# Decode attention front of a hybrid trunk step: own projections between tiles, cache blocks gathered in halves

## The chip, the cores and the metric

One Trainium2 chip, all eight cores of it. Each core runs the same program on its own inputs, with no communication between them. The metric is the device time in microseconds of the slowest core, the median over runs. The engines are named as in the profile: PE (TensorE matmul) and PEld (its weight loads), DVE (VectorE), ACT (ScalarE), POOL (GpSimd) and SP (SyncE, which here only issues DMAs).

## The reference

One inference step of one decoder layer, in float32. For a prompt of 1024 positions and for 8 decode sequences of one new token each:

```python
h = rms_norm(x, g_mix)
u_pool, c_q, c_kv, k_pe = split(h @ w_in)          # 512 | 384 | 256 | 32 columns
pool_out = window_means(u_pool, 2/4/8/16) ...      # 4 groups of 128 channels
q  = rms_norm(rope(rms_norm(c_q, g_q_a) @ w_uq))   # 8 heads, 64 + 32 wide
# decode: 8192 cached latents per sequence, reached through a page table
k  = rms_norm([ckv @ w_uk, kpe]);  p = softmax(q k);  ctx = p @ ckv;  out = ctx @ w_uv
x  = x + rms_norm([pool_out, attn_out]) @ w_o
x  = x + (silu(conv3(h2 @ w_gate)) * (h2 @ w_up)) @ w_down
```

## The kernel before

Each core takes 128 prompt rows (with a short halo) and one decode sequence. Its stages follow each other in the order in which the blocks of each engine are written out by hand: (1) the input projection and the queries; (2) the decode loop over the 8192 cached latents; (3) the latents and keys of all 1024 prompt positions; (4) prompt attention; (5) output projection and the gated MLP. Engines meet only through semaphores that the code names (`s["..."]`), and an engine does nothing out of its written order.

Stage 1. `own_part(n)` (L581 to L594) multiplies the 128-column block n of `w_in` with the normalised rows, 8 matmuls that the trace shows as 16 records. There are seven: parts 0 to 2 are the query latent `cq`, parts 3 to 6 the four pooling groups `uT`. After part 4 comes the query projection with `w_uq` (L619), then three quarters of part 5, then a small matmul `dec_done` (L624) that sums the squares of the decode query, then the rest of part 5 and part 6. From the sum, ACT makes a guess of the inverse root (L998, L999), DVE improves it by one Newton step (`newton_rsqrt`, L151 to L155) and writes the decode query `q_dec` and `q_pe` (L1301, L1302, semaphore `dec_ready`). PE then folds the query into `w_uk` (L700), and DVE splits the weights into a high and a low part (`wk_hi`, `wk_lo`).

Stage 2. The 8192 cached positions are 65 tiles of 128 (the last one is the new token). Eight tiles are one block, fetched by one indirect DMA of POOL (L458) through the page table: 128 rows of 9216 bytes, 1.18 MB. `turn(t)` transposes tile t (L663 to L665) two tiles ahead of its use and is where PE waits for the block (`gathered(c)`). ACT and DVE split the transposed tile into `c_hi` and `c_lo`; `keys(t)` is 12 matmul records at L673; ACT squares them (L1072), DVE sums them (L1334). The prompt queries are finished beside the loop: POOL squares them (`q_sq`, L464), `query_sums` on PE from t = 6 on, DVE rotates them at t = 5 and 6 (L1375, L1378), POOL makes the window sums (L468 to L474), scales `w_lat` (L477, the latent columns of `w_in`) and finishes the queries (L481 to L487, `q_ready`).

DMA order. SP issues the inputs, own parts 0 to 3, `w_uq` (1.5 MB), `q_rope`, part 4, `w_uk`, `w_ukT`, `ident`, parts 5 and 6; then it waits until block 0 has landed, and issues `w_lat` and seven constants (1.9 MB). POOL issues gather 0 when `w_uq` and `q_rope` have landed, and gathers 1 to 7 one behind the other when own part 6 has landed. Gathers 1 and 2 share one semaphore, so tile 8 waits for both; likewise 3 and 4, and 5 to 7.

Of the kernel before, what the change touches and what calls it, by code (L numbers as in the profile page):

```python
# [21 lines left out]
ALU = mybir.AluOpType  # L22
# [4 lines left out]
P = 128  # L27
D = 1024
DC = D // P
# [133 lines left out]
def build(nc, io, stack):  # L163
# [113 lines left out]
    w_own = o.place("w_own", [P, OC, DC * P])  # L277
# [30 lines left out]
        x_squared x_summed own_guessed h_ready own_done own_kept cq_squared cq_summed cq_normed  # L308
# [14 lines left out]
    own_in = [sem(f"own_in{n}") for n in range(OC)]  # L323
    slot_in = [sem(f"slot_in{n}") for n in range(max(GATHER_LOAD) + 1)]
# [6 lines left out]
    tile_of = lambda t: cache[:, t // PER, (t % PER) * RK:(t % PER + 1) * RK] if t < TILES else new_lat[:, 0:RK]  # L331
    rotary_keys = lambda t, n: cache[:, t // PER, PER * RK + t % PER * DR:PER * RK + (t % PER + n) * DR] if t < TILES else new_lat[:, RK:LAT]
# [9 lines left out]
    own_out = lambda n: bank(n + 1)[:, own_cols(n)] if n < OC - 2 else bank(OC - 1)[:, (n - OC + 2) * UW:(n - OC + 3) * UW]  # L342
# [4 lines left out]
    gathered = lambda c: (slot_in[GATHER_LOAD[c]], 16 * GATHER_LOAD.count(GATHER_LOAD[c]))  # L347
# [8 lines left out]
    def _(sp):  # L356
# [4 lines left out]
        def own_weights(n):  # L361
            c = OWN_ORDER[n]
            if n == 0:

                half = DC * P // 2
                sp.dma_start(w_own[:, c, 0:half], io["w_own"][c][:, 0:half]).then_inc(s["first_in"], 16)
                sp.dma_start(w_own[:, c, half:], io["w_own"][c][:, half:]).then_inc(own_in[n], 16)
            else:
                sp.dma_start(w_own[:, c, :], io["w_own"][c]).then_inc(own_in[n], 16)
# [1319 lines left out]
```

## Time and profile before

| | us |
|---|---|
| median of 3 runs | 409.29 |
| lowest run | 409.18 |
| the profiled execution's own time | 413.42 |
| its span on the slowest core (7) | 411.5 |
| spans of the eight cores | 401.3 to 411.5 |

| engine | busy us | share of the span |
|---|---|---|
| PE | 390.1 | 95% |
| DVE | 242.9 | 59% |
| ACT | 164.6 | 40% |
| POOL | 101.1 | 25% |

The profile is one execution; its time is 1.9 us longer than its span, and 4.1 us longer than the median of the runs. In every view, a time is counted from the first instruction of that core. PE is the busy engine in all stages but the first 47 us, and it is there that the cores differ.

### The profile page before, as it was taken

The numbers are of one execution on the slowest core, as the hardware profiler recorded it, in microseconds if no ns is written. First come the engines' busy times: TensorE is split into PE (matmuls) and PEld (weight loads), VectorE is DVE, ScalarE is ACT, GpSimd is POOL, SyncE is SP. The second block draws the span as 40 slices with busy tenths as digits, with TensorE's granted clock in tenths as the row PEclk, the third lists the DMA queues.
The fourth block names the chain that finished last, engine by engine and source line by source line (L and its number), as shares of the span: only waits on it lengthen the run. The fifth ranks groups of instructions, "written<-read, shape, count | busy, mean of one in ns | idle before, by whom it ended". The sixth has DMA issues, their size and how long they took to land.

```text
span 411.5 us, 8361 instructions; the slowest of 8 cores (401.3 to 411.5 us)
## 1 busy us (share of the span) xinstructions
PE 390.1 (95%) x3250; PEld 365.2 (89%) x3250; DVE 242.9 (59%) x612; ACT 164.6 (40%) x449; POOL 101.1 (25%) x123
## 2 busy tenths in 40 slices
PE   5785899999999999999999898999999999999996
PEld 5785799999999999999698465599999999999996
DVE  2411485665777676699977146626588888882000
ACT  3101357646877776585348354442211111110000
POOL 2006710293141123275612123312011011110000
PEclk9969599999999999999999999999999999999999
DMA  7988995008123200630000009969889887668910
GB/s 189 337 282 266 328 331 184 2 0 211 36 87 107 83 2 0 189 121 1 21 0 2 0 4 288 321 222 312 293 279 294 275 302 249 189 210 247 312 36 19
DMA packets 15129, 68.19 MB, mean 166 GB/s; under 512 B 2017, under 2 KB 3793, under 8 KB 10993
## 3 DMA queue, kind: packets, MB, share of 16 engines
q1 hardware_dynamic: 13762, 58.01, 44.7%
q0 software_dynamic: 1328, 9.65, 7.0%
q8 instruction: 26, 0.43, 0.4%
q14 instruction: 13, 0.11, 0.1%
HBM read 66.87 MB, written 0.78 MB: 164 GB/s over the span
## 4 chain that ended last, share of the span: by engine, by line
PE 84%; issue 7%; DMA 3%; POOL 2%; SPq 1%; DVE 1%; ACT 1%; POOLq 0%; DVEq 0%
PE banks L673 23%; PE banks L952 10%; PE banks L986 10%; PE banks L960 10%; PE banks L872 4%; DMA w_own<-in_w_own 3%; PE banks L817 3%; PE banks L741 2%; PE banks L742 2%; PE banks L831 2%; PE banks L745 2%; PE banks L664 2%; PE banks L772 2%; PE banks L665 2%; POOL probs L547 2%
## 5 line engine op out<-in xcount | busy, mean ns | idle before, releaser
L673 PE MATMUL banks<-wk_hi,c_hi 128*128 128x260 f32 x260 | 58.6, 307 | 0.5 <-DVE q_rot L1330 0.5
L673 PE MATMUL banks<-wk_hi,c_lo 128*128 128x260 f32 x260 | 53.0, 286 | 0.0
L673 PE MATMUL banks<-wk_lo,c_hi 128*128 128x260 f32 x260 | 52.8, 285 | 0.0
L1334 DVE TENSOR_REDUCE d_ss<-sq_d 128x8 f32<-128x512 f32 x65 | 44.4, 682 | 4.2 <-ACT sq_d L1072 1.8
L952 PE MATMUL banks<-h2T,ring 128*128 128x131 f32 x352 | 43.4, 275 | 0.4 <-DVE x1T L1519 0.4
L960 PE MATMUL banks<-h2T,ring 128*128 128x129 f32 x352 | 42.9, 275 | 0.0
L1318 DVE TENSOR_TENSOR c_lo<-banks,c_hi 128x256 fp32r<-128x256 f32 x65 | 27.3, 421 | 24.9 <-ACT c_hi L1051 24.8
L952 PEld LDWEIGHTS banks<-h2T,ring 128*128 128x128 f32 x352 | 41.4, 190 | 0.6 <-DVE x1T L1519 0.6
L673 PEld LDWEIGHTS banks<-wk_hi,c_hi 128*128 128x128 f32 x260 | 40.3, 192 | 1.0 <-DVE q_rot L1330 0.9
L960 PEld LDWEIGHTS banks<-h2T,ring 128*128 128x128 f32 x352 | 41.0, 191 | 0.0
L673 PEld LDWEIGHTS banks<-wk_lo,c_hi 128*128 128x128 f32 x260 | 40.8, 192 | 0.0
L673 PEld LDWEIGHTS banks<-wk_hi,c_lo 128*128 128x128 f32 x260 | 40.5, 190 | 0.0
L1072 ACT ACTIVATE sq_d<-banks 128x512 f32<-128x512 f32 x65 | 38.9, 599 | 1.9 <-PE banks L673 1.9
L986 PE MATMUL banks<-gT,ring 128*128 128x129 f32 x352 | 39.5, 274 | 0.0
L986 PEld LDWEIGHTS banks<-gT,ring 128*128 128x128 f32 x352 | 39.4, 191 | 0.0
L1051 ACT ACTIVATE c_hi<-banks 128x256 fp32r<-128x256 f32 x65 | 24.8, 384 | 25.3 <-PE banks L665 25.2
L1241 ACT ACTIVATE sig<-acc 128x129 f32<-128x129 f32 x22 | 6.9, 312 | 62.7 <-DVE acc L1542 62.7
L573 POOL TENSOR_TENSOR normed<-acc,ffn_root 128x129 f32<-128x129 f32 x22 | 9.1, 412 | 73.2 <-DVE acc L1542 73.2
L516 POOL TENSOR_TENSOR x_lo<-xT,x_hi 128x1024 fp32r<-128x1024 f32 x8 | 19.7, 2478 | 21.0 <-ACT x_hi L1091 21.0
L1561 DVE TENSOR_TENSOR x1T<-x1T,banks 128x129 f32<-128x129 f32 x8 | 2.3, 290 | 34.4 <-PE banks L986 34.4
L1548 DVE RECIPROCAL sig<-sig 128x129 f32<-128x129 f32 x22 | 21.1, 958 | 0.0
L592 PE MATMUL banks<-hT,w_own 128*128 128x147 f32 (+1 forms) x112 | 17.4, 319 | 3.6 <-DMA w_own<-in_w_own 3.6
(329 smaller groups left out, 767.7 us busy)
## 6 DMA issues: line engine op xcount, KB each, us to landing
ring<-in_w_gu SPq DMA_DIRECT2D x22, 1024.0 KB, 6.8
ring<-in_w_down SPq DMA_DIRECT2D x16, 704.0 KB, 5.5
x_nat<-in_x_nat SPq DMA_DIRECT2D x8, 512.0 KB, 3.4
xT<-in_xT SPq DMA_DIRECT2D x8, 512.0 KB, 4.4
w_o<-in_w_o SPq DMA_DIRECT2D x7, 512.0 KB, 9.2
w_own<-in_w_own SPq DMA_DIRECT2D x6, 512.0 KB, 12.0
w_uq<-in_w_uq SPq DMA_DIRECT2D x1, 1536.0 KB, 12.8
w_lat<-in_w_lat SPq DMA_DIRECT2D x1, 1152.0 KB
```

What stands on the lines that cost most here:

```text
L516: nc.gpsimd.tensor_tensor(x_lo[i % X_BUFS][:], xT[i % X_BUFS][:], x_hi[:, i % 2].bitcast(F32), ALU.subtract).then_inc(s["x_lo_set"], 1)
L592: last = nc.tensor.matmul(own_out(n), w_own[:, OWN_ORDER[n], k * P:(k + 1) * P], hT[:, k, own_cols(n)], start=(k == 0), stop=(k == DC - 1))
L673: last = nc.tensor.matmul(keys_of(t)[:, a, 0:SCORED], x[:, t % 3, ck, :], w[:, ck, a, :], start=(n == 0), stop=(n == len(terms) - 1))
L872: last = nc.tensor.matmul(bank(O_BANK[d % O_BANKS])[:, 0:T], w_out(d)[:, k * P:(k + 1) * P], mixT[:, k, :], start=(k == 0), stop=(k == DC ...
L952: last = nc.tensor.matmul(bank(GATE_BANK(f))[:, 0:T], w[:, 0, k, :], h2T[:, k, :], start=(k == 0), stop=(k == DC - 1))
L960: last = nc.tensor.matmul(bank(UP_BANK(f))[:, 0:YW], w[:, 1, k, :], h2T[:, k, HALO:T], start=(k == 0), stop=(k == DC - 1))
L986: last = nc.tensor.matmul(bank(6 + d % 2)[:, 0:YW], ring[:, n % RING, j * P:(j + 1) * P], gT[:, f, :], start=(f == 0), stop=(f == FC - 1))
L1051: run(c_hi[:, t % 3], bank(t % 2)[:, 0:2 * P].rearrange("p (c n) -> p c n", c=2), copy).then_inc(s["hi_done"], 1)
L1072: run(sq_d[:, t % 2, :].rearrange("p (a n) -> p a n", a=2), keys_of(t)[:, :, 0:SCORED - NH // 2], square).then_inc(s["squared"], 1)
L1318: tt(c_lo[:, t % 3], bank(t % 2)[:, 0:2 * P].rearrange("p (c n) -> p c n", c=2), c_hi[:, t % 3].bitcast(F32), ALU.subtract)\
L1334: vec.tensor_reduce(d_ss[:, t, :], sq_d[:, t % 2, :].rearrange("p (h d) -> p h d", d=DN), AX.X, ALU.add).then_inc(s["summed"], 1)
L1548: step(vec.reciprocal(z, z))
```

## The change

Only stage 1, the first tiles of stage 2 and the fetching of the cache are edited.

- SP's order: own parts 0 to 4, then `q_rope`, `w_uq`, `ident`, `w_ukT`, `w_uk`; then the wait for block 0; then own parts 5 and 6, `w_lat` and the constants. Parts 5 and 6 land in the space of cache block 7 (`w_own_late`) and share a semaphore.
- PE: own parts 5 and 6 leave the front and run after `keys(2)` and `keys(3)`; DVE keeps both at t = 5. The query sums start at t = 8 in place of 6, and DVE's two rotations move from t = 5 and 6 to t = 7 and 8.
- ACT squares the decode column of each query group straight from PSUM ahead of its copy; before, one square of all heads followed the three copies.
- The cache is stored as two arrays: `cache_a` holds the first four latent tiles of a block and its rotary keys (5120 bytes a row), `cache_b` the other four (4096 bytes). Each block takes two indirect DMAs. Tiles 0 to 3 need only the first half of block 0; every other block is waited for whole, by itself.
- POOL's gathers are spread out: block 1 after own parts 5 and 6 have landed, block 2 after `w_lat` and block 0, block 3 and then 4 and 5 behind the scaling of `w_lat`, blocks 6 and 7 behind `q_ready`, each also behind an earlier block's landing.
- `newton_rsqrt` is written with two fused operations: four instructions with two waits inside in place of five with four waits.

```diff
-EARLY_POOL = 2
-GATHER_LOAD = (0, 1, 1, 2, 2, 3, 3, 3)
-Q_SUMS_AT, NEW_AT, TOKENS_AT, HALO_AT, ROTARY_AT = 6, 22, 34, 44, 38
+EARLY = QC + 2
+GATHERED = ((0, 16), (1, 32), (0, 48), (1, 64), (0, 112), (0, 112), (1, 128), (1, 128))
+FIRST = PER // 2 * RK + PER * DR
+Q_SUMS_AT, NEW_AT, TOKENS_AT, HALO_AT, ROTARY_AT = 8, 22, 34, 44, 38
@@ newton_rsqrt
-    step(eng.tensor_scalar(out, sums, 1.0 / n, EPS, ALU.mult, ALU.add))
-    step(eng.tensor_tensor(tmp, guess, guess, ALU.mult))
+    eng.tensor_scalar(out, sums, 1.0 / n, EPS, ALU.mult, ALU.add)
+    step(eng.scalar_tensor_tensor(out=tmp, in0=guess, scalar=-0.5, in1=guess, op0=ALU.mult, op1=ALU.mult))
     step(eng.tensor_tensor(tmp, tmp, out, ALU.mult))
-    step(eng.tensor_scalar(tmp, tmp, -0.5, 1.5, ALU.mult, ALU.add))
-    return eng.tensor_tensor(out, tmp, guess, ALU.mult)
+    return eng.scalar_tensor_tensor(out=out, in0=tmp, scalar=1.5, in1=guess, op0=ALU.add, op1=ALU.mult)
@@ SP
-        for n in range(QC + 1):
+        for n in range(EARLY):
             own_weights(n)
-        for dst, name in ((w_uq[:], "w_uq"), (q_rope[DN:P], "q_rope")):
+        for dst, name in ((q_rope[DN:P], "q_rope"), (w_uq[:], "w_uq")):
             sp.dma_start(dst, io[name]).then_inc(s["uq_in"], 16)
-        own_weights(QC + 1)
-        for dst, name in ((w_uk[:], "w_uk"), (w_ukT[:], "w_ukT"), (ident[:], "ident")):
+        for dst, name in ((ident[:], "ident"), (w_ukT[:], "w_ukT"), (w_uk[:], "w_uk")):
             sp.dma_start(dst, io[name]).then_inc(s["uk_in"], 16)
-        for n in range(QC + 2, OC):
+        sp.wait_ge(*gathered(0))
+        for n in range(EARLY, OC):
             own_weights(n)
-        sp.wait_ge(*gathered(0))
         sp.dma_start(w_lat[:], io["w_lat"]).then_inc(s["lat_w_in"], 16)
@@ POOL
+        def gather(*chunks, landed=None):
+            for c in chunks:
+                at = bass.IndirectOffsetOnAxis(ap=index[:, c:c + 1], axis=0)
+                nc.gpsimd.indirect_dma_start(cache[:, c, 0:FIRST], None, io["cache_a"], at).then_inc(gathered(c)[0], 16)
+                nc.gpsimd.indirect_dma_start(cache[:, c, FIRST:], None, io["cache_b"], at).then_inc(landed or gathered(c)[0], 16)
         pool.wait_ge(s["uq_in"], 32)
-        for c in range(CHUNKS):
-            if c == 1:
-                pool.wait_ge(own_in[OC - 1], 16)
-            at = bass.IndirectOffsetOnAxis(ap=index[:, c:c + 1], axis=0)
-            nc.gpsimd.indirect_dma_start(cache[:, c, :], None, io["cache"], at).then_inc(slot_in[GATHER_LOAD[c]], 16)
-        pool.wait_ge(s["q_kept"], len(GROUPS) + 1)
+        gather(0, landed=slot_in[2])
+        pool.wait_ge(own_in[EARLY], 16 * (OC - EARLY))
+        gather(1)
+        pool.wait_ge(s["lat_w_in"], 16)
+        pool.wait_ge(*gathered(0))
+        gather(2)
+        pool.wait_ge(s["q_kept"], len(GROUPS))
         pool.wait_ge(s["q_swapped"], len(GROUPS))
-        pool.wait_ge(s["own_done"], OC)
+        pool.wait_ge(s["own_kept"], OC)
...
         nc.gpsimd.tensor_tensor(w_lat[:], w_lat[:], many("g_mix").unsqueeze(2).to_broadcast([P, DC, LAT]), ALU.mult)\
             .then_inc(s["w_lat_scaled"], 1)
+        pool.wait_ge(*gathered(1))
+        gather(3)
+        pool.wait_ge(*gathered(2))
+        gather(4, 5)
...
         nc.gpsimd.tensor_tensor(qT[0:DH], q_raw[:], q_root[:], ALU.mult).then_inc(s["q_ready"], 1)
+        pool.wait_ge(*gathered(3))
+        gather(6, 7)
@@ PE
-        pe.wait_ge(s["cq_squared"], 1)
+        pe.wait_ge(s["own_squared"], 1)
...
-        own_part(5, range(3 * DC // 4))
-        pe.wait_ge(s["q_kept"], len(GROUPS) + 1)
+        pe.wait_ge(s["own_squared"], 1 + len(GROUPS))
         nc.tensor.matmul(bank(7)[0:DH, 0:NH], ones[0:DH, 0:DH], dec_sq[:], start=True, stop=True).then_inc(s["dec_done"], 1)
-        own_part(5, range(3 * DC // 4, DC))
-        own_part(6)
@@ turn(t)
+            if t == PER // 2:
+                pe.wait_ge(slot_in[2], 16)
@@ the loop over tiles
-        pe.wait_ge(s["own_kept"], OC)
+        pe.wait_ge(s["own_kept"], EARLY)
...
             keys(t)
+            if t in (2, 3):
+                own_part(EARLY + t - 2)
@@ ACT
-        for g in range(len(GROUPS)):
+        for g, (h0, n) in enumerate(GROUPS):
             act.wait_ge(s["q_done"], g + 1)
+            run(dec_sq[:, h0:h0 + n], by_head(bank(Q_BANK[g])[0:DH], g)[:, :, DEC], square).then_inc(s["own_squared"], 1)
             run(group_heads(q_raw, g), by_head(bank(Q_BANK[g])[0:DH], g), copy).then_inc(s["q_kept"], 1)
-        act.wait_ge(s["q_kept"], len(GROUPS))
-        run(dec_sq[:], q_raw[:, :, DEC], square).then_inc(s["q_kept"], 1)
@@ DVE
-        for n in range(QC + 2, OC):
-            dve.wait_ge(s["own_done"], OC)
-            keep_own(n)
...
+            if t == 5:
+                dve.wait_ge(s["own_done"], OC)
+                for n in range(EARLY, OC):
+                    keep_own(n)
             if t >= 3:
                 key_sums(t - 3)
-            if t == 5:
+            if t == 7:
                 dve.wait_ge(s["q_squared"], 1)
...
-            if t == 6:
+            if t == 8:
```

## Rows read from the trace of the kernel before

**Rows 1.** Spans and mean granted TensorE clock by core.

```profile
core 0: 403.8 us, clock 0.990
core 2: 404.8 us, clock 0.987
core 7: 411.5 us, clock 0.979
```

**Rows 2.** Stretches of core 7: length, busy time by engine, clock, DMA share, GB/s.

```profile
0.00:47.18 47.18, 32.82 (x208) 31.63 (x208) 13.83 (x50) 8.70 (x21) 13.74 (x22) 0.86 0.87 276
47.18:166.30 119.12, 119.12 (x981) 116.43 (x982) 79.38 (x183) 80.12 (x248) 37.63 (x30) 0.98 0.32 102
166.30:411.50 245.20, 238.21 (x2064) 217.10 (x2063) 149.66 (x379) 75.78 (x183) 49.73 (x71) 1.00 0.55 176
```

**Rows 3.** Chain that ended last, core 7, first 50 us: start, length, what.

```profile
7.38 14.34 DMA w_own<-in_w_own
...
21.77 4.29 PE banks L592 x16
26.05 6.14 PE banks L619 x48
...
32.98 7.81 issue
...
47.18 2.97 PE banks L673 x12
```

**Rows 4.** The same chain on core 0, first 52 us.

```profile
31.88 1.50 PE banks L592 x12
33.38 0.11 PE banks L624 x2
...
34.71 0.36 DVE dec_tmp L154
...
35.81 0.21 DVE q_pe L1302
...
37.28 0.44 DVE uT L1271 x2
...
38.92 1.72 PE banks L673 x12
...
49.47 2.13 issue
```

**Rows 5.** Waits of ACT on cores 4 and 6, 30 to 47 us: total, times, longest.

```profile
ACT wk_hi L1062 <- remote: 3.1, 1, 3.1
...
ACT r_hi L1050 <- remote: 9.7, 1, 9.7
```

**Rows 6.** Timeline of core 7, 17 to 33 us: start, length, engine, operation [idle before].

```profile
19.95 1.26 POOL L458 DMA_INDIRECT cache<-in_cache,index  x1 [17.09 <-DMA q_rope<-in_q_rope]
...
21.77 4.29 PE L592 MATMUL banks<-hT,w_own 128*128 128x147 f32 x16 [3.34 <-DMA w_own<-in_w_own]
...
30.75 0.97 POOL L458 DMA_INDIRECT cache<-in_cache,index  x1 [9.54 <-DMA w_own<-in_w_own]
31.99 0.93 POOL L458 DMA_INDIRECT cache<-in_cache,index  x1 [0.27 <-issue]
```

**Rows 7.** Chain on core 2: the query projection.

```profile
24.43 5.40 PE banks L619 x48
```

**Rows 8.** DMA queues of core 6, 20 to 30 us: packets, MB, share of 16 engines.

```profile
DMA packets 815, 3.15 MB, mean 315 GB/s; under 512 B 96, under 2 KB 224, under 8 KB 686
...
q1 hardware_dynamic: 670, 1.96, 56.5%
q0 software_dynamic: 144, 1.18, 32.7%
```

**Rows 9.** Line 458 on core 7: the gathers' time from issue to landing.

```profile
DMA to landing us min/median/max: 10.7/21.9/30.9
```

**Rows 10.** Timeline of core 2, 43 to 52 us, POOL and DVE side by side.

```profile
45.45 4.03 POOL L477 TENSOR_TENSOR w_lat<-w_lat,cols 128x2304 f32<-128x2304 f32 x1
45.62 4.97 DVE L1375 TENSOR_TENSOR q_raw<-q_raw,q_rope 32x1048 f32<-32x1048 f32 x1
...
51.67 1.24 DVE L1378 TENSOR_TENSOR q_raw<-q_raw,q_rotated 32x1048 f32<-32x1048 f32 x1
```

More of the change, by code:

```diff
@@ L276, in build @@
     o = Area(nc, late_at, nc.sbuf_top)
-    w_own = o.place("w_own", [P, OC, DC * P])
+    w_own = o.place("w_own", [P, EARLY, DC * P])
+    w_own_late = Area(nc, wide_at + 4 * (CHUNKS - 1) * PER * LAT, wide_end).place("w_own_late", [P, OC - EARLY, DC * P])
+    own_weight = lambda n: w_own[:, n, :] if n < EARLY else w_own_late[:, n - EARLY, :]
     o = Area(nc, late_at, nc.sbuf_top)
@@ L322, in build @@
     s = {n: sem(n) for n in names}
-    own_in = [sem(f"own_in{n}") for n in range(OC)]
-    slot_in = [sem(f"slot_in{n}") for n in range(max(GATHER_LOAD) + 1)]
+    own_in = [sem(f"own_in{n}") for n in range(EARLY + 1)]
+    slot_in = [sem(f"slot_in{n}") for n in range(3)]
     xT_in, x_nat_in = [sem(f"xT_in{n}") for n in range(X_BUFS)], [sem(f"x_nat_in{n}") for n in range(2)]
@@ L328, in build @@
     block = stack.enter_context(nc.Block(no_gpsimd_drain=True))
-    tile_of = lambda t: cache[:, t // PER, (t % PER) * RK:(t % PER + 1) * RK] if t < TILES else new_lat[:, 0:RK]
-    rotary_keys = lambda t, n: cache[:, t // PER, PER * RK + t % PER * DR:PER * RK + (t % PER + n) * DR] if t < TILES else new_lat[:, RK:LAT]
+    lat_at = lambda k: k * RK + (PER * DR if k >= PER // 2 else 0)
+    tile_of = lambda t: cache[:, t // PER, lat_at(t % PER):lat_at(t % PER) + RK] if t < TILES else new_lat[:, 0:RK]
+    rotary_at = PER // 2 * RK
+    rotary_keys = lambda t, n: cache[:, t // PER, rotary_at + t % PER * DR:rotary_at + (t % PER + n) * DR] if t < TILES else new_lat[:, RK:LAT]
     heads_of = lambda g: GROUPS[g][1] * T
@@ L505, in _ @@
                 pool.wait_ge(*gathered(c))
-                src = cache[:, c, PER * RK:].rearrange("p (k n) -> p k n", n=DR)
+                src = cache[:, c, rotary_at:FIRST].rearrange("p (k n) -> p k n", n=DR)
                 nc.gpsimd.tensor_tensor(kpe_sq[:, c % 2], src, src, ALU.mult).then_inc(s["kpe_squared"], 1)
@@ L585, in own_part @@
             else:
-                pe.wait_ge(own_in[n], 16)
+                pe.wait_ge(own_in[min(n, EARLY)], 16 if n < EARLY else 16 * (OC - EARLY))
             for k in chunks:
@@ L591, in own_part @@
                     pe.wait_ge(s["h_ready"], k + 1)
-                last = nc.tensor.matmul(own_out(n), w_own[:, OWN_ORDER[n], k * P:(k + 1) * P], hT[:, k, own_cols(n)], start=(k == 0), stop=(k == DC - 1))
+                last = nc.tensor.matmul(own_out(n), own_weight(n)[:, k * P:(k + 1) * P], hT[:, k, own_cols(n)], start=(k == 0), stop=(k == DC - 1))
             if chunks[-1] == DC - 1:
@@ L1283, in _ @@
         last.then_inc(s["cq_normed"], 1)
-        for n in range(QC, QC + EARLY_POOL):
+        for n in range(QC, EARLY):
             dve.wait_ge(s["own_done"], n + 1)
@@ L1642, in shared_inputs @@
     pe = w_uq.reshape(RQ, NH, DH)[:, :, DN:]
+    ckv = a["cache_ckv"][0].reshape(-1, PER * RK)
     gate, up = (weight_blocks(a[n][0], DC) for n in ("w_gate", "w_up"))
@@ L1655, in shared_inputs @@
         "g_kv": a["g_kv_a"],
-        "cache": np.concatenate([a["cache_ckv"][0].reshape(-1, PER * RK), a["cache_kpe"][0].reshape(-1, PER * DR)], -1),
+        "cache_a": np.concatenate([ckv[:, :PER // 2 * RK], a["cache_kpe"][0].reshape(-1, PER * DR)], -1),
+        "cache_b": ckv[:, PER // 2 * RK:],
     }
```

16 lines of the change are left out of this document (7 added, 9 removed).

## The prediction

> **What bounds the kernel now.** I read four views in this order. First the spans by core: they are not alike. Core 7 needs 411.5 us where cores 0 and 2 need 403.8 and 404.8 [rows 1], and the metric is the slowest. Second the stretches of core 7: from the first key matmul at 47.18 to the end of the loop PE is busy for all 119.12 us, and the 245.20 us behind it hold no line that the diff touches except the Newton steps [rows 2]. So the end is set by when the first key matmul starts, plus what PE must do after it. Third the chain of waits before that point [rows 3, 4]: own part 4 arrives at 21.72, behind `w_uq` in SP's queue; PE had been idle for 3.34 us [rows 6], runs the part at half clock (4.29 us for 16 records, 0.27 each, where twelve records on core 0 take 1.50, 0.125 each), and only then begins the query projection. Behind the projection come the decode query and the weight split, and then the keys: 7.04 us on core 0 (31.88 to 38.92). On core 7 it is 15.0 us (32.19 to 47.18). Fourth the waits: the difference is in waits that PE's signals end late. Core 7's chain has 7.81 us of "issue" at 32.98 that no other work fills [rows 3]; on core 6 ACT waits 9.7 us for a transposed tile that PE had written, on core 4 3.1 us [rows 5]. Only cores 4 to 7 show it. It falls between 33 and 43 us, when seven gathers stand in POOL's queue one behind the other (the first at 30.75, 31.99) [rows 6] beside `w_lat` and the constants. The trace doesn't say why a signal is late; it shows the coincidence only.
>
> **The change, part by part.**
>
> *Order of loads, query projection.* Own part 4 now comes 1.57 MB earlier and is there when PE has finished part 3 at 18.4; it runs in the former gap, at full clock. `w_uq` comes half a MB later: it should land where part 4 landed, at 21.8 instead of 19.95 [rows 3, 6]. PE then idles about 1.3 us (20.5 to 21.8) instead of 3.34. The projection takes 6.14 us on core 7 and 5.40 on core 2 [rows 3, 7]; I take 5.8, as the gap is short but not nil. It ends at 27.6, before at 32.19.
>
> *From the projection to the keys.* Core 0 shows 7.04 us without a late signal [rows 4]. Out of it go: three quarters of part 5 ahead of the sum (1.50; a square of the last group and the signal take its place, which I put at 0.5, bounds 0.3 and 1.0), the two `uT` copies (0.44), and one waited step in the Newton root (L154, 0.36 on core 0; I take 0.3). 7.04 - 1.0 - 0.44 - 0.3 = 5.3. Keys start at 27.6 + 5.3 = 32.9.
>
> *Does block 0 come in time?* Gather 0 is issued at 21.8, with 1.1 MB of `ident`, `w_ukT`, `w_uk` ahead in SP's queue. Before, 3.15 MB flowed in 10 us with both queues busy, 1.18 of it the gather's [rows 8]. Now 1.8 to 2.3 MB must flow, at 315 GB/s 5.7 to 7.3 us: first half there by 27.5 to 29.1. PE's wait for it stands ahead of the folding matmuls, which can't start before the decode query is ready: that was 36.02 - 31.88 = 4.1 us behind the projection on core 0, now some 2.8, so 30.4. The load is hidden by 1.3 us or more. At worst it takes as long as before, 10.7 us from issue to landing (19.95 to 30.65, the least of the eight) [rows 6, 9], is there at 32.5 and puts the keys off by 2.1: that goes into the range.
>
> *Own parts 5 and 6 in the loop.* 32 records at 0.125 = 4.0 us of PE time [rows 4]. PE is never idle in core 7's loop [rows 2], so this is paid in full. Their weights are issued behind the wait for block 0, at about 28; 1.05 MB take 3.3 us at the rate of rows 8, so they land near 33 and are wanted at about 38.3 (32.9 and three tiles of 1.8). Behind SP's wait stand `w_lat` and the constants: `w_lat` was issued when block 0 had landed, 30.7, and is so again a little earlier. DVE's two copies (0.44) lie at t = 5 beside PE's work and cost nothing there.
>
> *Blocks 1 to 7.* Gather 1 is issued at 33, and tile 8 is turned at t = 6: 32.9 + 6 x 1.81 + 4.0 = 47.8, so it has 14.8 us. The two halves of a block cost POOL a second instruction of 0.94 + 0.27 us, eight times: 9.7 us more on an engine that is busy 37.63 of 119.12 us [rows 2, 6]. POOL's new waits hold back only `q_sq`, which waits anyway for part 6 (kept at about 44) and then has until DVE's rotation at t = 7, about 47. On core 0 PE lost 2.13 us at tile 8, where it waited for blocks 1 and 2 together [rows 4]; now block 1 counts alone. I keep 1.0 for a wait of this kind or of DVE's.
>
> *Clock.* Core 7's loop contains its cold start: 2.97 us for the first keys, where core 0 takes 1.72, and a mean clock of 0.98 over 119.12 us, 2.4 us in all [rows 2, 3, 4]. The new front has gaps of about 2 us before the folding matmuls, and parts 5 and 6 no longer fill them. I give half of the 2.4 back: loop 117.9.
>
> *Newton steps behind the loop.* One of them (attention norm, ahead of the output projection) lies on PE's path: -0.3.
>
> *Port.* DVE's rotations have both inputs in SBUF. On core 2 one of them took 4.97 us beside POOL's 4.03 us scaling of `w_lat`, the other 1.24 alone [rows 10]. The Trainium skill ("SBUF — State Buffer", Who interferes with whom) says that a VectorE instruction with two SBUF inputs and a GpSimd instruction that reads SBUF exclude each other, the first one holding the ports to its end; this row agrees. By that rule the order of arrival decides, and it is a rival below.
>
> **Sum**, against the profiled execution's 413.42: keys at 32.9, loop 117.9, own parts 4.0, tail 245.2 - 0.3 = 244.9; together 399.7. Plus 1.0 for a wait and 0.9 because the slowest of eight counts (cores 0 and 2 alone differ by 1.0 [rows 1]): 401.6. Plus 1.9 outside the span: **403.5 us**. The profiled execution was 4.1 us slower than the median of the runs, 409.29. I don't carry that over in proportion: it is the size of the late signals, which the forecast takes to be gone. Against the median 403.5 is 1.4% less. About 2% (8.2 us) is what a measurement of this kernel can tell from no change.
>
> **Rivals.**
> (a) *Nothing is left over* (25%): warm clock, no wait at tile 8, equal cores. 403.5 - 1.2 - 1.0 - 0.9 = 400.4, down to 399.8. For it: on core 0 the clock stayed full. Against it: all four cores whose front had gaps of more than 3 us started cold.
> (b) *The late signals stay and fall into the loop* (14%). SP's burst of own parts, `w_lat` and constants and gather 1 still flow between 28 and 40. A signal 3.1 to 7.8 us late [rows 3, 5] stalls a loop that works two tiles ahead by about 3 to 6: 406.5 to 409.5. Against it: the seven gathers in a row are gone.
> (c) *Port* (10%): DVE's second rotation, at about 49.5, meets the scaling of `w_lat`, which POOL starts at about 49.5 to 51. If POOL is first, DVE is held 4.97 - 1.24 = 3.7 us [rows 10], its `c_lo` is late and PE stops by 2.7 to 3.7: less the 1.0 already in the sum, 405.2 to 406.2.
> (d) *The other side: gather 1 is late* (6%). It is now chained behind block 0, SP's queue and own part 6. Gathers took 10.7, 21.9 and 30.9 us to land (least, median, most) [rows 9]. Issued at 33, 10.7 is in time; 21.9 gives a stop of 7, 411; 30.9 one of 16, 419.6. From a landing time of 24.7 us on it is slower than the 413.42 of before. Against it: the long ones stood behind other gathers, this one behind none.
> The forecast itself has 45%, 401.2 to 405.5.
>
> **Numbers.** Faster by over 2% is below 401.1: (a) and the edge of the forecast, 0.26. Slower by over 2% is above 417.5: most of (d), 0.05. The rest 0.69. The range goes from the floor of (a), 399.8, to the middle of (b)'s upper part, 409.0, and leaves out (d) and the ends of (a) and (b), some 15%.
>
> **What would show it.** Right: query projection from 21 to 22 us, ending near 27.5; first keys at 32 to 33.5 on all cores; no "remote" wait of 3 us or more on ACT; own parts as 32 records of 0.125 between tiles 2 and 4; spans of cores 4 to 7 no longer above those of 0 to 3. Wrong: a PE wait for the cache at tile 0, 4 or 8; a rotation on DVE of more than 3 us; first keys past 35; late signals on some cores at tiles 0 to 6.

## The result, and the profile after

| | before | after |
|---|---|---|
| median, us (20 executions each) | 409.69 | 410.89 |
| profiled execution, us | 413.42 | 413.11 |
| its slowest core, us | 411.5 (core 7) | 411.3 (core 6) |
| PE busy on that core, us | 390.1 | 389.8 |
| POOL busy | 101.1 | 109.8 |

The ratio of after to before is 1.0039, with a 95% interval of 1.0023 to 1.0054: no change by the bound of 2%, and if anything slower. The forecast was 403.5 with a range of 399.8 to 409.0. It was wrong: the time lies above the range. In some executions the cores of a die ran at a lower granted clock and took 1% to 13% longer; the ratios leave these out, and e1 to e4 and e13 have no ratio, as too few others were left, so that of them mainly the traces are used.

Spans and clock by core of the changed kernel (the view of [rows 1]):

```profile
core 0: 410.2 us, clock 0.979
...
core 2: 400.3 us, clock 0.995
...
core 5: 406.7 us, clock 0.996
core 6: 411.3 us, clock 0.988
core 7: 411.0 us, clock 0.986
```

Core 2 is where the forecast put the slowest core (399.7 + 1.9 = 401.6) and better. Cores 6 and 7 are where they were before. So on some cores the front gives what was forecast, and others lose all of it again. Core 7, and below it core 2, cut at the first key matmul and behind the last tile, as in [rows 2]:

```profile
0.00:32.70 32.70, 24.98 (x176) 23.74 (x176) 12.20 (x45) 8.64 (x23) 4.30 (x12) 0.97 0.82 262
32.70:165.60 132.90, 127.11 (x1018) 123.27 (x1019) 80.33 (x186) 80.83 (x249) 56.07 (x48) 0.97 0.43 125
165.60:411.00 245.40, 237.55 (x2059) 216.45 (x2057) 143.69 (x368) 75.56 (x180) 49.42 (x71) 1.00 0.58 175
```

```profile
31.34:155.62 124.28, 123.84 (x1018) 120.55 (x1019) 80.24 (x186) 80.59 (x249) 56.15 (x48) 0.99 0.45 137
```

On core 7 the keys start at 32.70 (forecast 32.9), 14.5 us earlier than before, and the loop is 13.8 us longer. 4.0 of it are the own parts. PE has 5.8 us of idle time in it, where it had none, and core 2 has 0.4. The last 4.0 us are PE at half clock, of which more below. What ended that idle time, in the waits of core 7 between 32 and 166 us, PE first, then ACT:

```profile
PE banks L688 <- ACT d_raw L1088: 5.6, 3, 3.1
```

```profile
ACT c_hi L1066 <- remote: 5.4, 1, 5.4
...
ACT x_nat L1092 <- DMA x_nat<-in_x_nat: 2.3, 1, 2.3
```

ACT was idle from 62.09, the transposes it waited for were done at 63.64, and it went on at 67.48: the signal came 3.8 us late. The profile calls such a wait "remote". In the same microseconds POOL issues gathers 3, 4 and 5, each in two halves (timeline of core 7):

```profile
61.02 0.94 POOL L460 DMA_INDIRECT cache<-in_cache_a,index  x1 [0.27 <-issue]
...
62.23 0.94 POOL L461 DMA_INDIRECT cache<-in_cache_b,index  x1 [0.27 <-issue]
...
63.44 0.94 POOL L460 DMA_INDIRECT cache<-in_cache_a,index  x1 [0.27 <-issue]
```

```profile
67.48 0.39 ACT L1066 ACTIVATE c_hi<-banks 128x256 fp32r<-128x256 f32 x1 [5.40 <-remote]
```

The name "remote" doesn't catch all of them. The same wait of ACT on core 6, and on core 0, which runs the same tile with the same row beside it:

```profile
69.48 0.38 ACT L1066 ACTIVATE c_hi<-banks 128x256 fp32r<-128x256 f32 x1 [3.68 <-PE banks L680]
```

```profile
67.46 0.38 ACT L1066 ACTIVATE c_hi<-banks 128x256 fp32r<-128x256 f32 x1 [1.59 <-PE banks L680]
```

The transposes were done at 67.36 on core 6 and at 67.42 on core 0. Held against the same tile on cores 0 to 3, all four cores of the other die are late beside this row: core 4 by 1.9 us, 5 by 2.6, 6 by 2.1 and 7 by 3.8. Beside gathers 6 and 7, four instructions near 90 us, the same four cores are late by 0.6 to 0.7.

Before, this waiting stood in the front ([rows 3, 5]); now it stands in the loop. Core 5 of the changed kernel lost more elsewhere. PE waited for block 1 at tile 8, and then the second rotation of DVE took 3.22 us where it takes 1.32 alone (core 5: PE, DVE, POOL):

```profile
51.08 0.30 PE L678 MATMUL banks<-ident,cache 128*128 128x128 f32 x1 [3.51 <-issue]
```

```profile
53.47 3.22 DVE L1395 TENSOR_TENSOR q_raw<-q_raw,q_rotated 32x1048 f32<-32x1048 f32 x1
```

```profile
51.55 4.04 POOL L487 TENSOR_TENSOR w_lat<-w_lat,cols 128x2304 f32<-128x2304 f32 x1
```

The rotation began while POOL scaled `w_lat`, and ended 1.1 us after the scaling's end at 55.59.

So there are four losses in the changed loop: late signals, a stretched rotation, a wait for block 1, a wait for `x_nat`. A fifth lies in front of it: on cores 0, 1 and 6 `w_uq` landed late and the projection ran slowly (chain of core 6, the place of [rows 7]). On core 6, the slowest, the keys start at 37.5 for that, and the loop then loses 2.1 and 0.7 us to late signals and 1.8 to `x_nat`.

```profile
20.52 3.05 issue
23.56 7.05 PE banks L635 x48
```

A wait of PE costs more than its own length where the clock falls behind it. PE of core 7 at its first keys, where core 0 of the kernel before took 1.72 ([rows 4]), and in the two stretches behind its late signal (chain, then windows; the clock is the third figure from the end):

```profile
32.70 2.97 PE banks L688 x12
```

```profile
68.00:70.00 2.00, 1.52 (x7) 1.52 (x8) 1.01 (x2) 1.94 (x6) 0.00 (x0) 0.63 1.03 305
70.00:72.00 2.00, 2.00 (x11) 2.00 (x11) 1.21 (x3) 1.01 (x5) 0.00 (x0) 0.52 0.42 123
```

The granted clock was near 0.5, the level of 1.2 GHz, in both places. Behind its wait for `x_nat` core 0 had 0.52 from 121 to 124 us. In their first 3 us of keys all eight cores of the changed kernel had 0.50 to 0.61; in the kernel before three of eight (0, 1 and 3) had 1.00.

### The profile page after: what moved, and what is told of

Its sections match the earlier page's. It is cut to its first block, busy times and chain, and to the rows that moved or that the text cites. A ratio compares the mean times of both kernels' runs of the same rounds, so it can differ in the third digit from the quotient of the medians.

```text
span 411.3 us, 8356 instructions; the slowest of 8 cores (400.3 to 411.3 us)
## 1 busy us (share of the span) xinstructions
PE 389.8 (95%) x3250; PEld 363.0 (88%) x3250; DVE 235.9 (57%) x597; ACT 164.5 (40%) x451; POOL 109.8 (27%) x131
## 4 chain that ended last, share of the span: by engine, by line
PE 83%; issue 6%; ACT 3%; DMA 2%; DVE 2%; POOL 2%; SPq 1%; POOLq 0%; ACTq 0%; DVEq 0%
PE banks L688 21%; PE banks L969 10%; PE banks L1003 10%; PE banks L977 10%; PE banks L889 4%; PE banks L834 3%; PE banks L608 2%; DMA w_own<-in_w_own 2%; PE banks L758 2%; PE banks L759 2%; PE banks L848 2%; PE banks L762 2%; PE banks L789 2%; PE banks L635 2%; PE banks L680 2%
## 5 line engine op out<-in xcount | busy, mean ns | idle before, releaser
L563 POOL TENSOR_SCALAR probs<-probs,inv 128x1024 f32<-128x1024 f32 x9 | 10.1, 1118 | 32.6 <-DVE inv L1506 32.6
```

## The experiments

Theory L: on one of the two dies PE's signals to ACT and DVE come late while POOL issues a long row of indirect DMAs; the change moved the row and did not remove it. The rivals: lateness belongs to the die or to the bytes; the four losses are too small to matter; the halves or the new front cost the time by themselves. All ratios are to the kernel before, run in the same job.

This table holds, for the profiled execution of each kernel, the cores on which a loss was seen, and its size in us (late signals of 0.5 and more, `x_nat` waits of 0.5, rotations of 2.5, tile 8 waits of 1). The late signals are those beside the row in the second column; a size is ACT's wait for the transposed tile, less the wait at the same tile on cores that aren't late (for the kernel before, the wait that the profile calls remote). The row is the longest at the place of gathers 3 to 5, or at the front. Gathers 6 and 7 are a row of their own later, of four instructions in halves and of two in whole blocks (e2 has them in its row; of the kernels with the old front only e8 issues them as a pair).

| kernel | row of gathers (instructions) | late signal | long rotation | tile 8 | x_nat | ratio |
|---|---|---|---|---|---|---|
| before | 1 to 7 (7) | 3.1 to 9.7 on 4 | 3.9 to 5.0 on 3 | 2 cores | none | 1 |
| after | 3 to 5 (6) | 1.9 to 3.8 on 4 | 3.2 on 1 | 1.2, 3.5 | 1.7 to 2.8 on 4 | 1.0039 |
| e1 | 3 to 5 (6) | 1.5 to 3.8 on 4 | 3.6, 4.9 | 3.1, 1.8 | none | |
| e2 | 3 to 7 (10) | 2.4 to 6.4 on 4 | 4.4 on 1 | 4 cores | none | |
| e3 | apart (2) | none | none | none | none | |
| e4 | 3 to 5 (3) | none | 5.1, 4.3 | 1.6, 2.5 | 0.6 to 1.4 on 3 | |
| e5 | apart (1) | none | none | 2.0 to 2.5 on 3 | none | 0.9959 |
| e6 | 1 to 6 (6) | 0.9 to 1.5 on 3 | 3.1 to 5.1 on 4 | 2.7 to 5.9 on 8 | none | 1.0124 |
| e7 | 3 to 5 (6) | 0.7 to 2.6 on 4 | 3.3 to 4.2 on 4 | none | none | 1.0016 |
| e8 | apart (1) | none | 3.4 to 5.3 on 8 | 2.1 on 1 | none | 0.9941 |
| e9 | apart (2) | none | none | 2.2 on 1 | none | 0.9982 |
| e10 | 3 to 5 (6) | 1.9 to 2.6 on 4 | 3.3 to 5.1 on 4 | 1.6 to 3.4 on 4 | none | 1.0023 |
| e11 | 4 and 5 (2) | none | none | 3.4 on 1 | none | 0.9906 |
| e12 | apart (1) | none | none | none | none | 0.9927 |
| e13 | 3 to 5 (6) | 2.2 to 2.6 on 3 | none | 1.4 to 1.8 on 4 | 3.1, 3.2, 0.5 | |
| e14 | 3 to 5 (3) | 0.5 on 1 | 4.1, 4.6 | 1.5 to 2.6 on 3 | 2.5 to 3.5 on 4 | 1.0013 |

### The row of gathers and the late signals (e2, e3, e4, e8)

e2, a longer row: `gather(6, 7)` directly behind `gather(4, 5)`.

```diff
         gather(4, 5)
+        pool.wait_ge(*gathered(3))
+        gather(6, 7)
...
-        pool.wait_ge(*gathered(3))
-        gather(6, 7)
```

> The changed kernel, with gathers 6 and 7 issued directly behind 4 and 5 (a row of five blocks, ten instructions, some 12 us) and not behind q_ready. POOL is idle there until about 76 to 78 us for q_guess, so q_ready should not move. Theory X: the stores of the states come 5 us earlier and land ahead of the third x_nat load, so the x_nat wait goes as in the run with late stores (1.5 to 2.5 us). Theory L (on cores 4 to 7, PE's signals to ACT and DVE come late while POOL issues a long row of indirect DMAs): the late signals at 60 to 68 us grow with the row, from 2 to 4 us to 4 to 8 us on cores 4 to 7, and nothing is won on the slowest core: ratio 1.003 to 1.012. If late signals have nothing to do with the row: ratio 0.998 to 1.000.

The late signals grew with the row, from 3.8 us at most to 6.4. ACT's waits of core 3 of this run, 55 to 75 us, while POOL issues ten gather instructions from 56.64 to 68.6:

```profile
ACT c_hi L1066 <- remote: 8.0, 1, 8.0
...
ACT r_hi L1065 <- remote: 0.7, 1, 0.7
```

Cores 0 to 3, at clocks of 0.983 to 0.992, needed 407.8 to 411.7 us; cores 6 and 7, with the same row, 401.5 and 402.1 and no late signal. Before and after had been traced with cores 4 to 7 as the die with the late signals; in the later jobs it was 0 to 3 (medians of the kernel before in the job of e5 to e8: 406.4 to 407.1 against 402.4 to 403.5). So one die has them, and it isn't always the same one. The jobs ran on different chips, so whether it is fixed on one chip isn't shown.

e3, the same instructions apart:

```diff
         ...tensor_tensor(q_sq[:], ...)
+        pool.wait_ge(*gathered(1))
+        gather(3)
...
+        pool.wait_ge(*gathered(2))
+        gather(4)
         ...tensor_tensor(w_lat[:], ...)
-        pool.wait_ge(*gathered(1))
-        gather(3)
-        pool.wait_ge(*gathered(2))
-        gather(4, 5)
+        gather(5)
```

> The changed kernel, with gathers 3, 4 and 5 no longer in a row: gather 3 behind q_sq, gather 4 ahead of the scaling of w_lat and gather 5 behind it; each is two instructions, 2.2 us, and 4 us or more of other work lies between. Gathers 6 and 7 stay. Theory L: late signals between 58 and 68 us are gone on cores 4, 6 and 7 (gaps between tiles of 4.5 to 6.4 us back to at most 2.6), the loop there is 2 to 4 us shorter, cores 4 to 7 no longer lie apart, ratio 0.997 to 1.001. Rival (any indirect DMA, or the bytes that they bring, delays the signals): as many us of delay, spread over 50 to 66 us, ratio 1.002 to 1.006. x_nat waits stay in both.

No late signal between 48 and 68 us on any core, on either die. The kernel was run again for its time (e9, below).

e4, the halves undone: one `indirect_dma_start(cache[:, c, :], ...)` for a block, `t == PER // 2` without its wait, semaphore counts to match.

> The changed kernel, with the halves undone: one array again (the first four tiles, the rotary keys, the other four: 9216 bytes a row), one indirect DMA for a block, tile 0 waits for the whole of block 0. Eight gather instructions in place of sixteen; order and waits of the rest unchanged. Theory L: the row of gathers 3 to 5 lasts 3.5 us in place of 7.1 and the late signals on cores 4, 6 and 7 fall by about half (1 to 2 us), POOL is free 4.8 us earlier in all. Against it stands what the half of block 0 gave: at most 1 to 2 us on the cores where keys start at 31 to 33 us, if block 0 lands whole after 33. Ratio 1.000 to 1.004 by theory L; 1.004 to 1.008 if the halves were worth their price.

Again no late signal, with the same bytes in the same place, in three instructions and not six. So it is the row that counts and not what it brings; whether by the number of its instructions or by the time they take (3.5 us for 7.1) can't be told apart here. The halves themselves gave nothing that can be seen. PE waited 1.0 to 2.2 us for the whole of block 0 on seven cores, but ahead of the decode query; from the end of the projection to the first keys the median core took 5.8 to 6.4 us in the five kernels with whole blocks (e4, e5, e6, e12, e14) and 5.3 to 6.6 in the seven with halves (after, e1, e2, e3, e9, e10, e13).

e8 puts the question to the kernel before: only the place of its gathers is changed.

```diff
-        for c in range(CHUNKS):
-            if c == 1:
-                pool.wait_ge(own_in[OC - 1], 16)
-            ...
+        gather(0)
+        pool.wait_ge(own_in[OC - 1], 16)
+        gather(1)
...      # gather(2) behind q_sq, (3) between the sums, (4) before the scaling
+        gather(5)
+        pool.wait_ge(*gathered(4))
+        gather(6)
...
+        gather(7)
```

> The kernel before, with nothing changed but where its gathers are issued: gather 1 behind own part 6's landing as before, 2 behind q_sq, 3 between the window sums, 4 ahead of the scaling of w_lat, 5 behind it, 6 and 7 when block 4 has landed. Theory L: no row, no late signals in the front; the slow die's keys start at 37 to 40 us in place of 41 to 47; its spans fall from 407 to 411 to 402 to 405, ratio 0.983 to 0.992 with nothing of the change in it. Rival (the late signals are a property of that die and of no row): keys stay at 41 to 47, ratio 0.998 to 1.005. A block that lands late (2 is now issued near 45 us and wanted at tile 16) would show as a PE wait on the cache and speak for neither.

Measured 407.57 us, ratio 0.9941 (0.9921 to 0.9961), without anything of the change. Spans by core:

```profile
core 0: 401.6 us, clock 0.996
...
core 1: 404.2 us, clock 0.992
...
core 6: 402.1 us, clock 0.996
core 7: 403.5 us, clock 0.996
die 0 (median of its cores): 402.7 us, clock 0.996
die 1 (median of its cores): 402.8 us, clock 0.996
```

The dies are alike, and keys start at 36.1 to 39.1 on all cores. That is the gain which the forecast counted on for core 7, and it comes from the gathers alone. It isn't the matter of one profiled execution: over all executions of that job used for the ratios, cores 0 to 3 of the kernel before took 3.2 us more than cores 4 to 7 (median of the differences of the means), and those of e8 0.0. The ratio is worse than I had expected (0.983 to 0.992); what was not expected is a long rotation on all eight cores, and e11 below gains when it is freed. The longest are on cores 1 and 7; core 1:

```profile
46.28 5.30 DVE L1385 TENSOR_TENSOR q_raw<-q_raw,q_rope 32x1048 f32<-32x1048 f32 x1
```

```profile
46.42 4.04 POOL L482 TENSOR_TENSOR w_lat<-w_lat,cols 128x2304 f32<-128x2304 f32 x1
```

Here, and on cores 4 and 7, DVE's record begins 0.14 to 0.15 us before POOL's, and still DVE was the one held.

### The parts by themselves (e6, e7)

e6 has the edits of stage 1 with whole blocks and the old row (gathers 1 to 6 when parts 5 and 6 have landed, 7 when they are kept):

```diff
         pool.wait_ge(own_in[EARLY], 16 * (OC - EARLY))
-        gather(1)
+        gather(1, 2, 3, 4, 5, 6)
```

> The edits of stage 1 alone: loads in the new order, parts 5 and 6 between tiles, the squares from PSUM, the fused Newton step; the cache in whole blocks, gathers 1 to 6 in one row as soon as parts 5 and 6 have landed (33 us), as in the kernel before, gather 7 when they are kept. Theory L: six gathers in a row at 33 to 40 us lie over the last step of the front and the first tiles; on the die whose signals come late, keys or the first tiles are 3 to 8 us late, spans there 404 to 410; on the other die 399 to 402. Ratio 0.990 to 1.000. If the row is not the cause, all cores gain 2 to 6 us: ratio 0.982 to 0.988.

Measured 415.03, ratio 1.0124 (1.0101 to 1.0146). I had this one wrong. Keys start at 31.9 to 37.0, so the front step holds, but PE waits 2.7 to 5.9 us at tile 8 on every core. Three things could make it wait, and weren't told apart: the tile is wanted earlier, blocks 1 and 2 share a semaphore, and six blocks flow at once. Four cores then have the long rotation on top. Late signals stand on three cores, 0.9 to 1.5 us, and vanish in the wait at tile 8. With the old gathers the faster front makes the kernel slower; the change needs its new gather order.

e7 has the edits of the cache (halves, order, waits) on the old stage 1:

```diff
-        for c in range(CHUNKS):
-            ...
+        gather(0, landed=slot_in[2])
+        pool.wait_ge(own_in[OC - 1], 16)
+        gather(1)
+        pool.wait_ge(s["lat_w_in"], 16)
+        pool.wait_ge(*gathered(0))
+        gather(2)
...      # 3, 4, 5 behind the scaling, 6 and 7 behind q_ready, as in the change
```

> The edits of the cache alone on the kernel before: halves, gathers in the new order behind the new waits, stage 1, rotations and query sums as before. Theory L: the row of seven beside the front is gone, so keys start at 37 to 39 us on all cores where the slow die had 41 to 47; the row of 3 to 5 (six instructions) falls into the loop and costs 2 to 5 us there, x_nat waits of about 2 us appear: spans on the late die 404 to 409, on the other 402 to 405, ratio 0.990 to 1.000. If the signals are late for another reason, keys still start at 41 to 47 on one die and the loop's losses come on top: ratio 1.005 to 1.015.

Measured 410.71, ratio 1.0016 (0.9995 to 1.0038). Keys start at 37.7 to 41.8, late signals stand in the loop on cores 0 to 3 (0.7 to 2.6 us, and up to 1.8 beside the row of gathers 6 and 7), and four cores of the eight have a rotation of 3.3 to 4.2 us. The order that removes the row from the front puts it and the scaling into the loop.

### The four losses, one by one (e1, e10, e14, e13, e9)

e1 and e10 are one kernel: the two stores of the pooling states moved behind the decode loop.

```diff
-        pool.dma_start(io["pool_own"], ...)
-        pool.dma_start(io["pool_s"], ...)
...
         pool.dma_start(io["ckv_own"], ...)
+        pool.dma_start(io["pool_own"], ...)
+        pool.dma_start(io["pool_s"], ...)
```

> The changed kernel, with POOL's two stores of the pooling states (30 KB each in rows of 60 to 240 bytes) moved from behind the window sums to behind the store of the own latents, long after the decode loop. Everything else is as changed. Theory X (stores of small rows, now issued behind gathers 6 and 7, lie over the third x_nat load and make its packets slow): ACT's wait for x_nat (2.2, 2.8, 1.7 and 2.3 us on cores 0, 1, 6 and 7) is gone, so are the gaps of 3.6 to 4.7 us between tiles near 110 us, and the kernel is 1.5 to 2.5 us faster than the changed one: 1.0039 of before falls to 0.998 to 1.000. Rival (gathers 6 and 7 themselves take the DMA from x_nat): the waits stay within half a us and the ratio stays at 1.003 to 1.005.

> Only the two stores of the pooling states moved behind the decode loop; the row of gathers 3 to 5 stays. ACT's wait for x_nat (1.7 to 2.8 us on four cores of the changed kernel) is on no core; late signals stay on one die (2 to 6 us on three or four cores). The slowest core is one with late signals, and may or may not have had the x_nat wait too: 0.5 to 2 us gained, ratio 0.999 to 1.003. If the x_nat wait comes from gathers 6 and 7 and not from the stores, it is still there and the ratio stays at 1.002 to 1.006.

The x_nat waits are gone on all 16 cores of the two runs, and the median `x_nat` load (rows of a prompt block for ACT, 512 KB) lands in 3.3 to 3.7 us (e1), where the changed kernel has 3.9 to 6.0. But e2 has the stores where the change has them, with gathers 6 and 7 out of the way, and shows no wait and 3.5 to 3.9 us either: it takes both ahead of the load. e10: 412.05, ratio 1.0023 (1.0002 to 1.0045). That is 0.2% below 1.0039, and the intervals overlap: what this loss costs the kernel isn't clear of noise. e10 also shows how often the stretched rotation comes: on the four cores that waited at tile 8, and on no other. Core 5:

```profile
51.92 0.30 PE L678 MATMUL banks<-ident,cache 128*128 128x128 f32 x1 [1.62 <-issue]
```

```profile
54.31 5.11 DVE L1395 TENSOR_TENSOR q_raw<-q_raw,q_rotated 32x1048 f32<-32x1048 f32 x1
```

A wait of 1.6 us for block 1 moves the rotation by so much that it starts inside the scaling and takes 3.8 us longer. PE, which works two tiles ahead, feels less of it: it stood 1.6 us for the block and 1.9 for `c_lo`, and the loop of core 5, first to last sum, took 123.6 us where core 6, without either, took 119.2. The Trainium skill ("SBUF — State Buffer", Who interferes with whom) has it that such a pair excludes each other until the first is done; these rows agree, from 3.2 us (scaling half done) to 5.1 us. The order of the recorded starts does not always say who is first: see e8.

e14, whole blocks alone, run again:

> Only the halves undone: gathers 3 to 5 are three instructions in a row in place of six. No core waits for a late signal; the rotation under the scaling of w_lat stays on the cores whose block 1 is late (4.3 to 5.1 us), and the x_nat wait (2 to 3 us) on some. Ratio 0.998 to 1.002: the slowest core is now one with a long rotation, on either die. If halves are not what makes the signals late, ratio 1.002 to 1.006 with waits for late signals on one die.

Measured 411.70, ratio 1.0013 (0.9995 to 1.0031). Late signals are gone but for 0.5 us on core 0, the other three losses are there; core 3 has three of them at once (2.6 us at tile 8, a rotation of 4.1, `x_nat` 3.3) and is the slowest with 410.7. The slowest core is now on either die: in 6 of 10 executions among cores 0 to 3, where e10, with the row of six, had it there in 9 of 9. Curing one loss of four moves the metric little, as the slowest of eight cores finds another.

e13, only the scaling of `w_lat` moved behind gathers 4 and 5:

> The changed kernel with POOL's scaling of w_lat moved from in front of gathers 3 to 5 to behind them; nothing else. If the second rotation of DVE (1.32 us alone, 3.2 to 5.1 where block 1 is late and the rotation starts while POOL scales) is a loss of its own, it now takes 1.3 us on every core, also where PE waits 1.6 to 3.4 us at tile 8, and those cores gain 2 to 3.8 us. The row of gathers stays, so late signals stay on one die, some 4 us earlier. Ratio 0.999 to 1.003 (one of two losses cured; the slowest core mostly has late signals). Were the lock no loss, 1.003 to 1.006.

The second rotation took 1.24 to 1.32 us on all cores, also on the four that waited 1.4 to 1.8 us at tile 8. Core 1:

```profile
52.00 0.30 PE L678 MATMUL banks<-ident,cache 128*128 128x128 f32 x1 [1.81 <-issue]
```

```profile
54.39 1.25 DVE L1395 TENSOR_TENSOR q_raw<-q_raw,q_rotated 32x1048 f32<-32x1048 f32 x1
```

Two executions took 410.8 and 412.7, too few for a ratio. Late signals of 2.2 to 2.6 us stayed on cores 0, 2 and 3.

e9 is e3 again: gathers apart, and by that the scaling late as well.

> Gathers 3, 4 and 5 of the changed kernel issued apart (3 behind q_sq, 4 ahead of the scaling of w_lat, 5 behind it), still in halves, stores of the states where the change has them. By theory L no core waits for a late signal, and the rotation of DVE no longer lies under POOL's scaling, which starts some 7 us later: loop 118.5 to 121 us everywhere, slowest core 405 to 407 where block 1 lands late or w_uq does; ratio 0.994 to 0.999 of before, against 1.0039 for the changed kernel. Rival (instructions of a gather, not their row, cost the time): 1.002 to 1.006. The x_nat wait should stay on some cores, since the stores stay.

Measured 409.79, ratio 0.9982 (0.9957 to 1.0007): no long rotation, and no late signal but 0.6 to 0.7 us on cores 0 to 3 beside gathers 6 and 7, four instructions in a row. The x_nat wait was 0.3 at most, though gathers 6 and 7 and the stores stayed and the loads took 4.0 to 5.6 us; e7 has both ahead of the load too, and no wait. So both are needed for a wait and don't always bring one; what else decides is open.

### Versions without the losses (e5, e12, e11)

e5: whole blocks, gathers as in e3, stores as in e1.

> The changed kernel with three things together: whole blocks (one indirect DMA each), gather 3 behind q_sq, gather 4 ahead of the scaling of w_lat and gather 5 behind it, and the two stores of the pooling states moved behind the decode loop. If the three losses found so far (late signals beside the row of gathers, the rotation on DVE under POOL's scaling of w_lat, the wait for the third x_nat load) are all there is, the loop is 118.3 to 120 us from the first to the last sum on every core at full clock, where the changed kernel has 119.2 to 127.5, and the cores lie at 400 to 405 us: 403.5 to 406 in all, 0.985 to 0.993 of before. If something else makes the slow cores, the loop stays over 122 on some of them and the ratio is 0.995 or more.

Measured 408.09, ratio 0.9959 (0.9941 to 0.9978). The loop, first to last sum on DVE, is 118.7 to 119.6 us on five cores. On cores 3, 5 and 7 it is 121.5 to 121.8, and there PE waits at tile 8 for block 1: gather 1 was issued at 37.0 to 37.4, when parts 5 and 6 had landed, and not at 33.

e12: e5 with gather 1 ahead of that wait.

```diff
-        pool.wait_ge(own_in[EARLY], 16 * (OC - EARLY))
+        pool.wait_ge(*gathered(0))
         gather(1)
```

> The kernel of whole blocks, spread gathers and late stores (0.9959), with gather 1 issued as soon as block 0 has landed in place of behind own parts 5 and 6 (there it was issued at 37.0 to 37.4 us on the cores that then waited 2.0 to 2.5 us for it at tile 8). Theory: the wait at tile 8 is gone, the loop is 118.8 us on all cores, the slowest core falls from 405.8 to 403.5 to 404.5: ratio 0.990 to 0.994. Rival: parts 5 and 6, now sharing the DMA with block 1, land after 40 us and PE waits for them behind keys(2), 1 to 4 us on most cores: ratio 0.996 to 1.004.

Measured 408.06, ratio 0.9927 (0.9902 to 0.9952). The loop is 118.7 to 119.7 us on all cores; none of the four losses is left. What remains is the front: 401.8 us on core 2, whose keys start at 33.03, and 405.7 on core 0, whose projection started at 23.4 and keys at 36.5.

e11: the kernel before with its gathers apart and the scaling behind gather 6; the cut is against e8.

```diff
-        gather(4)
-        ...tensor_tensor(w_lat[:], ...)
-        gather(5)
+        gather(4, 5)
         pool.wait_ge(*gathered(4))
         gather(6)
+        ...tensor_tensor(w_lat[:], ...)
```

> The kernel before with its gathers apart as in the run that gave 0.9941, and POOL's scaling of w_lat moved behind gather 6 (near 58 us), so that no rotation of DVE lies under it: the rotations took 3.75 to 5.30 us at 1.64 alone. The gap at that tile falls from 4.5 to 6.4 us to 2.3 to 2.6 on all cores, the loop from 115.2 to 118.1 to 114.3 to 116 us, cores at 399.5 to 402: ratio 0.986 to 0.991. If the long rotation hid a wait for something else (block 1, 2), the gap moves to a PE wait there and nothing is gained: 0.993 to 0.996.

Measured 407.54, ratio 0.9906 (0.9883 to 0.9929), the lowest of all, though its interval overlaps that of e12. The rotation takes 1.24 on every core (timeline of core 1):

```profile
45.40 1.24 DVE L1383 TENSOR_TENSOR q_raw<-q_raw,q_rope 32x1048 f32<-32x1048 f32 x1
```

It has nothing of the change but the idea to issue gathers apart. With both kernels cured, the one with the new stage 1 (0.9927) is not ahead of the one with the old (0.9906): keys start at 34.6 us on the median core and not at 38.0, 3.4 us earlier, and the own parts that moved into the loop are 4.0 us of PE. The two cancel. The prediction's own numbers had little more for a core without late signals: keys at 32.9 and not 38.9, less 4.0.

## Why the prediction was wrong, point by point

- *Order of loads, query projection*: right on five cores. On core 7 it began at 21.29 (forecast 21.8) and took 5.65 us (5.8). Wrong on cores 0, 1 and 6: `w_uq` came after 22.1 to 23.6, and 7.0 to 8.6 us of projection followed, at a granted clock of 0.50 (core 0) and 0.69 (cores 1 and 6) from 24 to 28 us. The forecast had one number for eight cores.
- *From the projection to the keys*, 5.3 us: right, 5.8 on core 7 (26.94 to 32.70) and 5.3 to 6.9 on the eight. Block 0: right. PE waited up to 1.0 us for its first half on three cores, ahead of the decode query, and core 5, with the 1.0, has its keys at 31.5.
- *Own parts in the loop*, 4.0: right, 2.00 us for each (the chain of core 7). *Behind the loop* 244.9: core 7 has 245.4.
- *Clock, half of 2.4 given back, loop 117.9*: mis-sized. Without the own parts the loop took 128.9 us on core 7, and 120.3 on core 2, which has none of the four losses. The warm start didn't come on any core. The evidence was there before: core 2 of the kernel before, with no late signal, also took its first 3 us of keys at 0.57. And behind its late signal core 7 ran at half clock a second time, which the price of rival (b) had no term for.
- *Weights of parts 5 and 6 near 33, gather 1 with them, 1.0 us kept for a wait*: mis-sized. Gather 1 was issued at 33.6 to 37.8, and tile 8 cost 1.2 and 3.5 us on two cores of the changed kernel, 1.4 to 3.4 on up to four of eight in other runs. It is rival (d) in small, at a price of 2 and not of 7.
- *Blocks 1 to 7: "POOL's new waits hold back only `q_sq`"*: this step failed. They also decide when the rest of POOL's queue runs: the row of gathers 3 to 5 and the scaling of `w_lat` moved onto the first tiles, gathers 6 and 7 and the stores behind them onto the x_nat loads. POOL's 9.7 us of extra instructions were priced as busy time of an idle engine. Their real price was that they doubled the row's length: three instructions gave no late signal but 0.5 us on one core of 16 (e4, e14), six gave 0.7 to 3.8 us on three or four cores in every run that had them.
- *"The late signals, which the forecast takes to be gone"*: this is the step that cost most. Rival (b) had it at 14% and 406.5 to 409.5, and put it down to SP's burst between 28 and 40; they came at 60 to 69, beside the row, 1.9 to 3.8 us on cores 4 to 7. In [rows 5, 6] the row of gathers, `w_lat` and the constants all coincided, and only a run could have told them apart. I saw that the row of seven was gone and didn't ask where its members went.
- *Rival (c), the port*: it happens (core 5, and up to four of eight cores in e10), as the sequel of the wait at tile 8. I had priced it as a case by itself at 10%; it and (d) come together, and cost the loop some 4 us (e10, core 5: 123.6 against 119.2).
- *The x_nat wait* was foreseen by nobody: 1.7 to 2.8 us on four cores.
- *The basis*: the sum was made against core 7, whose lead over the others was late signals. Cores 0 to 3 stood at 401.3 to 404.8 before, and against those the forecast span of 401.6 is a gain of 0 to 3 us. The 1.4% was nearly all the end of the late signals. By itself that gave 0.6% (e8), and 0.9% with the rotation freed (e11).

Where the gain went, on core 7 in the loop, first to last sum, less own parts: 123.5 us against 114.4 before. Core 2 has the same work in 115.2. Of the 8.3 us between the two, the gaps between sums say 4.6 for the late signal and the half clock behind it (6.3 and 1.9 us where core 2 has 2.5 and 0.9, less 0.2 after them), 2.4 for x_nat (4.2 for 1.8), 1.1 near tile 25, where gathers 6 and 7 are issued, and 0.7 at the start, less 0.5 at tile 7.

## What to carry to other kernels

A stall that coincides with a burst is not gone when the burst is moved: follow each instruction of it to its new place, and ask what runs beside it there. Price a change on the median core as well as on the slowest, and take small losses on eight cores as a maximum, not as a mean: four losses of 2 to 5 us, each on a few cores, held the metric until all were cured. A wait of 1.6 us can cost some 4 if it shifts an instruction under one that blocks it. And a wait of the busy engine is longer than it looks if its clock falls behind it.

## What the runs showed of the hardware

- Late signals go with a row of gather instructions, and grow with it: one or two at a time none (e5, e8, e11, e12: 32 cores), three 0.5 us on one core of 16 (e4, e14), four (gathers 6 and 7 in halves) 0.6 to 0.7 on all four cores of a die in after, e9 and e13 and up to 1.1 in e10 and 1.8 in e7, six 0.7 to 3.8, ten up to 6.4; seven in the kernel before stood beside waits of 3.1 to 9.7. They are on one die only, not always the same one. Over all executions used for the ratios the two dies differ by 3.0 to 3.2 us in the kernel before and 3.9 in the changed one, and by 0.0 to 0.5 in e5, e8, e9, e11 and e12. Why the signal is late, and what of the two dies differs, is open; it was only shown what takes it away.
- PE's granted clock was near 0.5 behind two of its waits in the loop, on core 7 behind the late signal (0.52) and on core 0 behind `x_nat` (0.52), and stayed at 1.00 through the waits of 1.6 and 1.9 us of e10's core 5. What makes the difference isn't shown.
- Two stores of 30 KB with short rows took 9 to 16 us to land behind gathers 6 and 7, 6 to 13 with these gathers issued earlier (e2), and 3 to 7 us behind the loop (e1).
- Of a pair that excludes each other, mostly the second pays. DVE's rotation took 1.24 to 2.25 us away from POOL's scaling and up to 5.1 when it began inside it. In e8 it took 5.3 on three cores though its record began 0.14 to 0.15 us ahead; on core 1 of the kernel before it was 0.17 ahead, took 1.24, and the scaling had 4.96. What decides so near a start isn't shown. In e2 on core 6 it won by 0.01 us, and the scaling had the long time:

```profile
51.10 1.24 DVE L1395 TENSOR_TENSOR q_raw<-q_raw,q_rotated 32x1048 f32<-32x1048 f32 x1
```

```profile
51.11 5.12 POOL L487 TENSOR_TENSOR w_lat<-w_lat,cols 128x2304 f32<-128x2304 f32 x1
```
